# Gates' first product on four column groups, and x of tiles 3 to 8 read as channels

### What does this kernel compute?

```python
h = rmsnorm(x, g_norm) * (1.0 + scale[:, None]) + shift[:, None]      # scale, shift, gate from c
z = h @ w_in                                                            # 1024 -> 7184
(pv, pg, q, k, v, gg, a_low, mg_pool, mg_gla) = jnp.split(z, SPLIT_POINTS, axis=-1)
y_pool = group_matmul(causal_multiscale_pool(pv)) * pool_scale * jax.nn.silu(pg)
log_a = jax.nn.log_sigmoid(a_low @ w_alpha_up + b_alpha) / 16.0         # a_low: 16 wide
o = gla_chunked(q, k, v, log_a)                                         # 4 heads
y_gla = rmsnorm(o, g_gla_head) * jax.nn.silu(gg)
merged = (jax.nn.sigmoid(mg_pool) * (y_pool @ w_pool_out)
          + jax.nn.sigmoid(mg_gla) * (y_gla @ w_gla_out))
return rmsnorm(x + gate[:, None] * (merged @ w_out), g_final)
```

### What was edited?

Two parts. In the gates' first product the eight matmuls go in turn to four groups of 32 array columns, each group summing two of the eight channel blocks in its own 32 PSUM partitions; the weights are padded from 16 to 32 columns, all 128 partitions are evicted, and the second product, with its weights repeated four times over 128 rows, adds the four partial sums. For tiles 3 to 8 the host also gives x with channels on partitions (`xT`). ScalarE and GpSimd still make 1/rms from x in 128-token pieces; it is written to HBM (XW), read back to all 128 partitions (XB), and VectorE multiplies it onto `xT` (XG), four channel blocks at a time, before ScalarE applies scale and shift. Transposes, VectorE's scaling and its eviction are gone in those tiles. The core of the diff:

```diff
# order of the steps, tiles 1 and 2 (pair_steps); f counts the filling steps
-        if f in (44, 46):
-            out.append(("XL", 2, (f - 44) // 2))
-        if f in (58, 61):
-            s = (58, 61).index(f)
-            out += [("XA", 2, s), ("XL", 2, s + 2)]
+        if f in (38, 40):
+            out.append(("XL", 2, (f - 38) // 2))
+        if f in (44, 47, 51, 54):
+            s = (44, 47, 51, 54).index(f)
+            out += [("XA", 2, s), ("XW", 2, s)]
+            if s < 2:
+                out.append(("XL", 2, s + 2))
+        if f == 50:
+            out += [("XT", 2, k) for k in range(4)]
...
-        if j in (0, 4):
-            out.append(("XA", 2, 2 + j // 4))
+        if j == 0:
+            out.append(("XB", 2, 0))
+        if j == 6:
+            out += [("XG", 2, 0)] + [("XT", 2, k) for k in range(4, 8)]
...
-            out += [("XP", 2, s) for s in range(NSUB)] + [("XF", 2, 0)]
+            out.append(("XG", 2, 1))
...
# order of the steps of one later tile (tile_steps)
-        if nxt and f in (4, 10, 15, 22):
-            s = (4, 10, 15, 22).index(f)
-            out.append(("XA", ti + 1, s))
+        if nxt and f in (3, 6, 10, 13):
+            s = (3, 6, 10, 13).index(f)
+            out += [("XA", ti + 1, s), ("XW", ti + 1, s)]
             if s + 2 < NSUB:
                 out.append(("XL", ti + 1, s + 2))
+        if nxt and f == 4:
+            out += [("XT", ti + 1, k) for k in range(4)]
+        if nxt and f == 18:
+            out.append(("XB", ti + 1, 0))
+        if nxt and f == 24:
+            out += [("XG", ti + 1, 0)] + [("XT", ti + 1, k) for k in range(4, 8)]
...
         if nxt and f == 29:
-            out += [("XP", ti + 1, s) for s in range(NSUB)] + [("XF", ti + 1, 0)]
+            out.append(("XG", ti + 1, 1))
...
-        w_up = A.new([16, 512], BF16)
-        wal = A.new([128, 8, 16], BF16)
+        w_up = A.new([128, 512], BF16)
+        wal = A.new([128, 8, 32], BF16)
...
+        rsx = A.new([128, 2, NSUB], F32)
+        rs_b = A.new([128, T], F32)
...
-        alT = A.new([16, T], BF16)
+        alT = A.new([128, T], BF16)
...
+        xch = [A.view(offG + 2048 * i, [128, T], F32) for i in range(4)]
...
# TensorE, step "al"
                     for k in range(8):
-                        r = eng.matmul(pb[0:16, :], lhsT=wal[:, k, :], rhs=hTt[:, k, :], start=(k == 0), stop=(k == 7))
+                        c0 = 32 * (k % 4)
+                        r = eng.matmul(pb[c0:c0 + 32, :], lhsT=wal[:, k, :], rhs=hTt[:, k, :], start=(k < 4), stop=(k >= 4),
+                                       tile_position=(0, c0))
...
# ScalarE
+                elif step == "XG":
+                    for k in range(4 * i, 4 * i + 4):
+                        w.wait_ge(S["x_mul"], 8 * (ti - 2) + k + 1)
+                        r = eng.activation(out=hTt[:, k, :], in_=xch[k % 4], func=AF.Identity, scale=g1_col[:, k:k + 1], bias=shift_col[:, k:k + 1])
+                        r.then_inc(S["x_hTa"], 1)
                 elif step == "al":
-                    eng.copy(out=alT, in_=ps1("al", ti, 0)[0:16, :]).then_inc(S["e_al"], 1)
+                    eng.copy(out=alT, in_=ps1("al", ti, 0)).then_inc(S["e_al"], 1)
...
# VectorE
-                elif step == "XA":
+                elif step == "XA" and ti < 2:
...
+                elif step == "XG":
+                    w.wait_ge(S["d_rb"], 16 * (ti - 1))
+                    for k in range(4 * i, 4 * i + 4):
+                        w.wait_ge(S["d_xc%d" % (k % 4)], 16 * (2 * (ti - 2) + k // 4 + 1))
+                        eng.tensor_tensor(out=xch[k % 4], in0=xch[k % 4], in1=rs_b, op=ALU.mult).then_inc(S["x_mul"], 1)
...
# GpSimd, step "XA", writes 1/rms of tiles 3 to 8 to rsx[:, ti % 2, i]
+                    else:
+                        w.wait_ge(S["d_rw"], 64 * (ti - 3))
+                        rs = rsx[:, ti % 2, i:i + 1]
...
# SyncE (the DMA queue)
+                    if n >= 10:
+                        w.wait_ge(S["x_sq"], n - 1)
...
+                elif step == "XW":
+                    w.wait_ge(S["x_rs"], n + 1)
+                    w.wait_ge(S["d_rb"], 16 * (ti - 3))
+                    eng.dma_start(out=rscr[ti % 2, i * 128:(i + 1) * 128].rearrange("(p o) -> p o", o=1), in_=rsx[:, ti % 2, i:i + 1]).then_inc(S["d_rw"], 16)
+                elif step == "XB":
+                    w.wait_ge(S["d_rw"], 64 * (ti - 1))
+                    w.wait_ge(S["x_mul"], 8 * (ti - 2))
+                    eng.dma_start(out=rs_b, in_=rscr[ti % 2:ti % 2 + 1, :].to_broadcast([128, T])).then_inc(S["d_rb"], 16)
+                elif step == "XT":
+                    if i < 4:
+                        w.wait_ge(S["e_q"], done("q", ti - 1, 3))
+                    else:
+                        w.wait_ge(S["x_hTa"], 8 * (ti - 1) + i - 3)
+                    eng.dma_start(out=xch[i % 4], in_=dr["xT"][ti, :, i * T:(i + 1) * T]).then_inc(S["d_xc%d" % (i % 4)], 16)
...
# the host lays out the inputs
+        m["xT"] = f(m["x"].reshape(NT, T, 8, 128).transpose(0, 3, 2, 1).reshape(NT, 128, 8 * T))
-        w_alpha_up=f(inputs["w_alpha_up"][0]), g_final=f(inputs["g_final"]))
+        w_alpha_up=f(np.tile(pad16(np.asarray(inputs["w_alpha_up"][0], dtype=np.float32), 0), (4, 1))), g_final=f(inputs["g_final"]))
```

More of the change, by code:

```diff
@@ L346, in build_nc @@
     din("x", [NTOK, D])
+    din("xT", [NT, 128, 8 * T])
     din("cols", [128, 54])
     din("w_blk", [len(NAMES), 128, 4096])
-    din("w_al", [128, 128])
+    din("w_al", [128, 256])
     din("w_pool_group", [128, 2048])
-    din("w_alpha_up", [16, 512])
+    din("w_alpha_up", [128, 512])
     din("g_final", [D])
@@ L354, in build_nc @@
     scr = nc.dram_tensor("wscr", [len(USE), 128, 8 * 512], BF16, kind="Internal").ap()
+    rscr = nc.dram_tensor("rscr", [2, T], F32, kind="Internal").ap()
     order = steps(NT)
@@ L456, in build_nc @@
         names += ["d_cols", "d_wup", "d_wal", "d_wpg", "d_gfin", "d_x0", "d_x1"] + ["d_xs%d" % n for n in range(8)]
+        names += ["d_xc%d" % k for k in range(4)] + ["d_rw", "d_rb"]
         names += ["d_xr%d" % s for s in range(4)] + ["d_y%d" % s for s in range(4)] + ["d_yp%d" % s for s in range(4)]
@@ L459, in build_nc @@
         names += ["k_zero", "k_ident", "k_tri", "k_fill", "k_const", "k_sc", "k_nb", "k_g1", "k_mod", "k_diag"]
-        names += ["m_XP", "x_sq", "x_mean", "x_rs", "x_hn", "x_hT", "x_hTa", "g_ln", "g_scan", "g_geb", "g_dec", "g_done", "s_bf",
+        names += ["m_XP", "x_sq", "x_mean", "x_rs", "x_hn", "x_hT", "x_hTa", "x_mul", "g_ln", "g_scan", "g_geb", "g_dec", "g_done", "s_bf",
                   "o_sq", "o_mean", "o_rs", "o_yg", "p_old", "p_hist", "p_add", "p_comb", "p_fix", "p_out", "w_tmp", "w_sg", "w_so",
@@ L492, in tile_in @@
         def tile_in(w, ti):
-            w.wait_ge(S["x_hT"], 4 * (ti + 1))
-            w.wait_ge(S["x_hTa"], 4 * (ti + 1))
+            if ti < 2:
+                w.wait_ge(S["x_hT"], 4 * (ti + 1))
+                w.wait_ge(S["x_hTa"], 4 * (ti + 1))
+            else:
+                w.wait_ge(S["x_hTa"], 8 * ti)
         def tensor(eng):
@@ L1001, in gpsimd @@
                     w.wait_ge(S["x_sq"], n + 1)
-                    w.wait_ge(S["x_hn"], n - 1)
-                    rs = stat[:, 2 + n % 2:3 + n % 2]
+                    if ti < 2:
+                        w.wait_ge(S["x_hn"], n - 1)
+                        rs = stat[:, 2 + n % 2:3 + n % 2]
+                    else:
+                        w.wait_ge(S["d_rw"], 64 * (ti - 3))
+                        rs = rsx[:, ti % 2, i:i + 1]
                     eng.tensor_scalar(out=rs, in0=stat[:, n % 2:n % 2 + 1], scalar1=1.0 / D, scalar2=EPS, op0=ALU.mult, op1=ALU.add).then_inc(S["x_mean"], 1)
@@ L1064, in sync @@
                     r0 = ti * T + i * 128
-                    if n >= 8:
+                    if n >= 10:
+                        w.wait_ge(S["x_sq"], n - 1)
+                    elif n >= 8:
                         w.wait_ge(S["x_hn"], n - 1)
@@ L1160, in make_in_maps @@
     as_cols = lambda a: np.asarray(a, dtype=np.float32).reshape(-1, 128).T
+    pad16 = lambda a, axis: np.concatenate([a, np.zeros_like(a)], axis=axis)
     b_ada = inputs["b_ada"][0]
     shared = dict(
-        w_blk=f(np.stack(blk)), w_al=f(w["w_in"][:, AL_COL:AL_COL + 16].reshape(8, 128, 16).transpose(1, 0, 2).reshape(128, 128)),
+        w_blk=f(np.stack(blk)), w_al=f(pad16(w["w_in"][:, AL_COL:AL_COL + 16].reshape(8, 128, 16).transpose(1, 0, 2), 2).reshape(128, 256)),
         w_pool_group=f(np.asarray(inputs["w_pool_group"][0]).reshape(4, 2, 128, 256).transpose(2, 0, 1, 3).reshape(128, 2048)),
-        w_alpha_up=f(inputs["w_alpha_up"][0]), g_final=f(inputs["g_final"]))
+        w_alpha_up=f(np.tile(pad16(np.asarray(inputs["w_alpha_up"][0], dtype=np.float32), 0), (4, 1))), g_final=f(inputs["g_final"]))
     maps = []
```

### What does the profiler show before the change?

One profiled execution on the slowest core, in us unless ns is written; L12 is line 12 of the kernel. 1 busy time (PEld: TensorE's weight loads), 2 busy tenths in 40 slices (PEclk: granted clock), 3 DMA queues, 4 the chain that ended last, 5 costly groups with the idle time before them and its releaser, 6 DMA issues.

```text
span 1303.1 us, 19432 instructions; the slowest of 8 cores (1298.4 to 1303.1 us)
## 1 busy us (share of the span) xinstructions
PE 1238.6 (95%) x6628; PEld 602.8 (46%) x6628; DVE 664.6 (51%) x893; ACT 528.5 (41%) x1011; POOL 159.9 (12%) x295
## 2 busy tenths in 40 slices
PE   2679899999999999999999999999999999999996
PEld 1244445554444554445544455445544455444542
DVE  1158733444859244573447543583544734465335
ACT  1354056334153452536434354335525364343531
POOL 2201001111013010021101110021100111012001
PEclk9989899999999999999999999999999999999998
DMA  9999715957555554455625464265634555344631
GB/s 175 204 219 211 195 34 145 216 124 185 216 200 174 202 219 149 171 166 194 222 101 188 159 254 175 103 220 195 226 134 171 175 201 206 118 145 164 226 114 65
DMA packets 38432, 226.77 MB, mean 174 GB/s; under 512 B 4528, under 2 KB 4544, under 8 KB 17088
## 3 DMA queue, kind: packets, MB, share of 16 engines
q1 hardware_dynamic: 34272, 197.70, 42.5%
q0 software_dynamic: 4064, 27.84, 13.4%
HBM read 215.61 MB, written 37.75 MB: 194 GB/s over the span
## 4 chain that ended last, share of the span: by engine, by line
PE 84%; DVE 7%; DMA 5%; issue 2%; ACT 1%; POOL 0%; DVEq 0%; POOLq 0%; SPq 0%; ACTq 0%
PE ps L529 61%; PE ps L541 15%; DMA arena<-w_blk 3%; DMA arena<-x 2%; DVE arena L914 2%; PE ps L650 1%; PE ps L636 1%; PE ps L643 1%; PE ps L637 1%; DVE arena L956 1%; PE ps L577 1%; PE ps L569 1%; DVE arena L963 1%; DVE arena L919 1%; PE ps L615 1%
## 5 line engine op out<-in xcount | busy, mean ns | idle before, releaser
L529 PE MATMUL ps<-arena 128*128 128x512 bf16 x4096 | 902.0, 380 | 10.2 <-DMA arena<-w_blk 6.4
L529 PEld LDWEIGHTS ps<-arena 128*128 128x128 bf16 x4096 | 399.4, 98 | 482.9 <-issue 18.9
L541 PE MATMUL ps<-arena 128*128 128x512 bf16 x1024 | 227.7, 379 | 4.8 <-DVE arena L963 4.1
L541 PEld LDWEIGHTS ps<-arena 128*128 128x128 bf16 x1024 | 98.5, 98 | 125.8 <-issue 11.6
L914 DVE TENSOR_TENSOR arena<-arena 128x1024 f32<-128x1024 f32 (+3 forms) x80 | 98.9, 1236 | 50.3 <-ACT arena L768 43.0
L808 DVE TENSOR_SCALAR arena<-arena 128x1024 bf16<-128x1024 f32 x32 | 24.1, 753 | 129.5 <-POOL arena L1006 129.5
L724 ACT CAST arena<-ps 128x1024 bf16<-128x1024 f32 x32 | 32.4, 1013 | 142.0 <-PE ps L541 142.0
L881 DVE SCALAR_TENSOR_TENSOR arena<-arena,ps 128x256 f32<-128x256 f32 x128 | 53.0, 476 | 53.9 <-PE ps L643 53.9
L941 DVE TENSOR_TENSOR arena<-ps,arena 128x512 bf16<-128x512 f32 x64 | 44.1, 690 | 66.5 <-PE ps L529 66.2
L963 DVE TENSOR_TENSOR arena<-ps,arena 128x1024 f32<-128x1024 f32 x32 | 39.0, 1219 | 70.8 <-PE ps L541 70.8
L968 DVE SCALAR_TENSOR_TENSOR arena<-arena 128x1024 f32<-128x1024 f32 x32 | 40.8, 1281 | 63.2 <-POOL arena L1040 63.2
(11 more groups left out here) (93 smaller groups left out, 941.9 us busy)
## 6 DMA issues: line engine op xcount, KB each, us to landing
arena<-wscr SPq DMA_DIRECT2D x120, 1024.0 KB, 5.7
arena<-x SPq DMA_DIRECT2D x64, 512.0 KB, 6.8
arena<-w_blk POOLq DMA_DIRECT2D x26, 1024.0 KB, 15.8
wscr<-arena SPq DMA_DIRECT2D x20, 1024.0 KB, 12.5
y<-arena SPq DMA_DIRECT2D x32, 512.0 KB, 6.0
arena<-w_pool_group POOLq DMA_DIRECT2D x1, 512.0 KB, 28.1
arena<-g_final SPq DMA_DIRECT2D x1, 512.0 KB, 38.5
arena<-w_al POOLq DMA_DIRECT2D x1, 32.0 KB, 23.8
```

The costliest lines, as they stand in the source:

```text
L529: r = eng.matmul(pb, lhsT=sl[:, k, c0:c0 + 128], rhs=rhs[:, k, :], start=(k == 0), stop=(k == 7))
L541: r = eng.matmul(pp[:, cb * 512:(cb + 1) * 512], lhsT=lhs[:, k, s * 128:(s + 1) * 128], rhs=sl[cb][:, k, :], start=(k == 0), stop=(k == 7))
```

### How fast was the old version?

| what | value |
|---|---|
| time, median of 3 (lowest to highest) | 1304.8 us (1304.59 to 1304.93) |
| the profiled execution, its own time | 1304.67 us |
| its span on the slowest core | 1303.1 us |
| spans of all cores | 1298.4 to 1303.1 us |
| mean granted TensorE clock, by core | 0.990 to 0.997 |
| TensorE matmul busy | 1238.6 us (95%) |
| VectorE, ScalarE, GpSimd busy | 664.6, 528.5, 159.9 us |
| DMA moved | 226.77 MB, mean 174 GB/s |

### What was expected?

TensorE, busy 95% of the span, was taken to bound every full tile. From 1304.8 us, less 10.7 for transposes and 7.4 for the gates' first product, came 1286.7 us; 1286.5 was predicted, range 1281 to 1295.

### Did it help?

Slower: a run takes 18.6% more time than it did.

The changed kernel takes 1547.49 us (median of 5, 1541.32 to 1552.71) against 1304.59 us before (median of 5, 1304.5 to 1304.93): 1.1858 times as long, 95% interval 1.1824 to 1.1891. All eight cores lose alike, with spans of 1535.2 to 1545.9 us.

The account below looks back on a forecast made before the run.

Parts of the forecast that it names:

- additions that lie beside the path: VectorE drops a 0.75 us scaling and four evictions, gains eight 0.69 us multiplications; ScalarE gains four evictions; no time added.
- TensorE bounds the tile, so only its own work counts, if the operands come in time: Every full tile: TensorE busy 95% of the span, so only work leaving or entering its order changes the time.
- The transposes, 10.7 us: TensorE, tiles 3 to 8: removing 32 transposes a tile saves 1.79 us each tile, 10.7 us in all.
- the first product, 7.4 us: Gates' first product on four column groups: 0.9 us a tile instead of 1.83, saving 7.4 us over 8 tiles.
- The second half of x as channels lands in 6.8 us and leaves 3 us spare: VectorE's second four multiplications: x pieces there near 653 us, about 3 us spare before its eviction at 658.85 us.
- The round trip of 1/rms has about 10 us: Writing 1/rms to HBM and reading it back: about 10 us available, so no time added.
- The strongest way to lose, late x or broadcast, at 1311 us: Queue also carries weights; landing takes 15.8 us, VectorE holds TensorE 4 us in 6 tiles, 24 us; slower: chance 0.05.

### Why was the prediction wrong?

It forecast 1286.5 us (its own sum gives 1286.7), from two savings on TensorE and additions that lie beside the path. The kernel took 1547.49 us.

**The main cause.** For tiles 3 to 8 the change stores 1/rms as 128 pieces of 4 bytes that fill 512 adjacent bytes of HBM, four times a tile, in the same DMA queue as x and the weights. While such a store is under way the core's other transfers land late. Without the 24 stores and with all else of the change the kernel took 1287.55 us beside 1303.09 before; with them, but each piece 2 KB from the next and every wait kept, 1292.72 beside 1304.84. (In both runs the broadcast read a row of x.) Put alone into the kernel before, adjacent stores cost 57 us and spread ones 1 us (1360.06 beside 1303.09, 1305.94 beside 1304.88, one execution each).

**TensorE bounds the tile, so only its own work counts, if the operands come in time.** The condition failed. TensorE's idle time rose from 64.5 us (1303.1 - 1238.6) to 292.2 us (1545.9 - 1253.7), 227.7 of the 242.8 us that the span grew. Its busy time rose by 15.1 us although there was less to do (1216.1 us busy without the stores), since after the holes the granted clock fell: in the changed kernel it was 0.50, the lower level of 1.2 GHz, from 764 to 775 us, where TensorE had stood idle since 755.4, and 0.83 from 775 to 800:

```profile
732.00:764.00 32.00, 19.53 (x100) 9.98 (x100) 7.37 (x11) 8.15 (x26) 2.71 (x6) 0.88 1.21 98
764.00:775.00 11.00, 0.00 (x0) 0.00 (x0) 0.28 (x1) 0.00 (x0) 0.00 (x0) 0.50 0.85 187
775.00:800.00 25.00, 20.93 (x92) 8.85 (x93) 15.40 (x25) 9.82 (x16) 0.00 (x0) 0.83 0.76 232
```

(From to, length, busy TensorE matmul, weight load, VectorE, ScalarE, GpSimd, granted clock, DMA share, GB/s.) The first row also shows the stall in the DMA: its engines are recorded as more than full (1.21), and move 98 GB/s.

**The transposes, 10.7 us, and the first product, 7.4 us.** Both savings are real. Without the stores TensorE's busy time is 22.5 us below before (1216.1 against 1238.6) and the time 15.5 us lower, near the 18.1 forecast. That closeness is in part luck, as the product's term was too small and its effect on the time smaller still: it came out at 0.55 us a tile and not 0.9, so 10.2 us in 8 tiles, since the eight weight loads did not add up one after another. The 98 ns taken for each is also that of another product's full loads; its own, of 16 columns, take 85 to 90 ns. Alone in the kernel before, the product brought 5.6 us, while in the first two tiles a wait for weights from HBM grew.

**The second half of x as channels lands in 6.8 us and leaves 3 us spare.** This is one of the two steps that failed: the landing time was taken from a kernel that had no such stores in its queue. It became 17.5 us for x and 16.9 for x as channels; without the stores they were 8.7 and 7.9 us. The stores themselves were given no cost in the sum.

**The round trip of 1/rms has about 10 us.** This is the other, and the dearer one: of the 201.6 us that VectorE stood before its multiplications, 158.8 were for the broadcast and 42.7 for x as channels. No row was behind the 10 us. In tiles 4 to 8 the last store took 29.49 to 33.19 us to land and the broadcast 7.93 to 10.42 us more. With spread stores it was 5.9 and 9.3 us in the median, 15.2 together, and VectorE then waited 9.4 us in all for the broadcast. But the wait for the stores to land was not the cause by itself: with the broadcast no longer waiting for the stores the kernel still took 1537.03 us, as it stood behind them in the queue and landed after 36.2 us. On four of the eight cores that run was 66 to 129 us shorter, so there the wait had its part.

**The strongest way to lose, late x or broadcast, at 1311 us.** The right place, another cause and far too small: the late landing was laid to the weights in the queue, not to the stores, and taken as one delay per tile. There are four stores a tile, each with x pieces, weights or the broadcast behind it. ScalarE and VectorE take their steps in the kernel's order, so each late piece stops them ahead of their evictions, and TensorE then waits for a free place in PSUM. ScalarE waited 186.0 us for x in the changed kernel (27.5 before), VectorE 201.6 us for the broadcast and x as channels, and TensorE 135.2 us for one group of ScalarE's evictions. SyncE was held too, with up to 17.45 us to issue four loads behind a store (1.84 to 2.67 with spread stores).

What stays open: why the stores alone cost 57 us, and in the change, at the same steps, 258 us (1547.49 against 1289.3, which is the time before, 1304.59, times the ratio of 0.9883 measured without the stores). The queue is not loaded more by them there: its time, share times span, rose by 272 us for the stores alone and by 291 us in the change. So what differs is how much of the delay the engines wait out. That the change puts reads which the engines need soon behind each store fits this, as ScalarE waited 92.8 us for x with the stores alone and 186.0 us in the change, but no run took these readers away one by one. That the 128 writes follow one another at one place in memory is an inference from adjacent against spread; the trace doesn't show it. The Trainium skill, DMA: Bandwidth & Descriptors, Specifications, says that below 512 bytes the DMA reads, modifies and writes. If that made the price by the small size alone, the spread stores would be as dear as the adjacent ones; they cost 1 us, so here it is the shared place that counts.

### What carries over to other kernels?

Be wary of writing a column of per-partition scalars straight to adjacent HBM addresses from a busy queue: 512 bytes in 128 pieces held up megabytes behind them. Price a small store by what stands behind it in its queue, not by its bytes, and give the landing of every new transfer a number before calling a round trip hidden. Spreading the pieces 2 KB apart took the price away (1292.72 us beside 1304.84), but how the spread numbers would then be read back was not tried, as that run's broadcast read a row of x. Making the value contiguous in one partition first, or keeping it on chip, was not tried either.

### What did the runs show of the hardware?

- 128 pieces of 4 bytes to 512 adjacent bytes, among loads in the same queue: 29.49 to 33.19 us for the last store of tiles 4 to 8 in the changed kernel, and 582 packets of 2 KB and up over 3 us in the run with such stores alone. To places 2 KB apart: 7.1 us to landing in the median, and no such packet on the slowest core.
- 24 such adjacent stores add 272 us to the time of the queue in the kernel before (its share times the span), 11.3 us each.
- The stall is not on the small packets' records (9 ns in the median) but on the large ones', up to 14.8 us; the DMA share reads 1.21 while 98 GB/s move, where before the change a share of 0.91 went with 301 GB/s (620 to 630 us).
- Eight matmuls with 128x32 weights and 512 columns in turn on four column groups: 0.55 us, against 1.83 us for the same eight with 128x16 weights one after another, 3.3 times as fast. The Trainium skill, TensorE: Matmul & The Clock Gate, Why this matters for your kernels, has 2.38 times for three column groups with weights of 32 columns; the four groups here gave more.
